# Second mixer of a two-layer network: gate chain, convolutions and SiLU products in other places of the steps

**Profile.** The page is one execution under the profiler, slowest core; times in us unless marked ns, Lnnn a source line. Parts: engine busy times, 40 slices in busy tenths (PEclk is TensorE's granted clock), DMA queues, the critical chain, the costliest instruction groups (busy, mean ns, idle before and its releaser), DMA issues.

```text
span 5288.2 us, 70746 instructions; the slowest of 8 cores (5271.8 to 5288.2 us)
## 1 busy us (share of the span) xinstructions
PE 4927.4 (93%) x24650; PEld 2322.7 (44%) x25136; DVE 1832.1 (35%) x3003; ACT 1586.4 (30%) x3159; POOL 866.0 (16%) x1085
## 2 busy tenths in 40 slices
PE   6999999899998999999999999996778769999999
PEld 3444444344444444444444444443334334444444
DVE  1222222465665222222222222226687742222222
ACT  2111121255554121121111112116676632222221
POOL 1000000244444000000100000012444430000000
PEclk9999999999999999999999999998898889999999
DMA  9533444422223854444731111141122153111111
GB/s 171 95 88 86 90 85 104 136 77 75 80 81 114 191 107 91 94 99 100 180 112 52 52 48 48 56 120 47 57 73 72 69 171 112 52 48 48 48 56 48
DMA packets 130148, 467.44 MB, mean 88 GB/s; under 512 B 18072, under 2 KB 30376, under 8 KB 127016
## 3 DMA queue, kind: packets, MB, share of 16 engines
q1 hardware_dynamic: 89224, 313.93, 17.7%
q0 software_dynamic: 40576, 148.94, 15.9%
HBM read 445.56 MB, written 166.25 MB: 116 GB/s over the span
## 4 chain that ended last, share of the span: by engine, by line
PE 80%; DVE 6%; issue 4%; DMA 4%; ACT 3%; POOL 1%; SPq 1%; another core or an unknown queue 0%; DVEq 0%; ACTq 0%; POOLq 0%
PE PA L505 22%; PE PB L510 22%; PE PC L528 22%; PE PC L1266 2%; PE PA L814 2%; PE PD L196 1%; PE PB L628 1%; DMA stage<-e_w_out 1%; PE PB L717 1%; DMA xld<-hA 1%; DMA hA<-xres 1%; PE PA L710 1%; PE PB L648 1%; PE PA L754 1%; DVE tA L1697 1%
## 5 line engine op out<-in xcount | busy, mean ns | idle before, releaser
L505 PE MATMUL PA<-xnT,wg 128*128 128x512 bf16 x5506 | 1322.2, 380 | 17.5 <-DMA wg<-ffn_wgu 7.0
L510 PE MATMUL PB<-xnT,wg 128*128 128x512 bf16 x5515 | 1320.7, 380 | 6.0
L528 PE MATMUL PC<-wd,hT 128*128 128x512 bf16 x5520 | 1218.1, 380 | 20.0 <-DMA wd<-ffn_wd 13.6
L430 ACT ACTIVATE sil<-PA 128x512 f32<-128x512 f32 x704 | 419.9, 596 | 2622.6 <-PE PA L505 2548.5
L460 DVE TENSOR_TENSOR hT<-sil,PB 128x512 bf16<-128x512 f32 x704 | 484.1, 688 | 1861.2 <-PE PB L510 1819.2
L528 PEld LDWEIGHTS PC<-wd,hT 128*128 128x128 bf16 x5632 | 551.1, 98 | 681.8 <-issue 19.2
L510 PEld LDWEIGHTS PB<-xnT,wg 128*128 128x128 bf16 x5632 | 551.0, 98 | 666.0 <-issue 2.1
L505 PEld LDWEIGHTS PA<-xnT,wg 128*128 128x128 bf16 x5632 | 545.9, 98 | 650.1 <-issue 17.6
L164 POOL TENSOR_SCALAR ms<-ss 128x1 f32<-128x1 f32 x224 | 52.5, 235 | 3285.9 <-ACT xnt L158 2820.0
L472 DVE SCALAR_TENSOR_TENSOR xres<-PC,xres 128x512 f32<-128x512 f32 x256 | 176.7, 691 | 1007.6 <-PE PC L528 897.2
L158 ACT ACTIVATE xnt<-xld 128x1024 bf16<-128x1024 f32 x192 | 201.2, 1048 | 165.1 <-DMA xld<-hA 138.3
(11 more groups left out here) (270 smaller groups left out, 4017.4 us busy)
## 6 DMA issues: line engine op xcount, KB each, us to landing
hA<-xres SPq DMA_DIRECT2D x96, 512.0 KB, 2.8
xld<-hA SPq DMA_DIRECT2D x96, 512.0 KB, 4.6
xres<-hA SPq DMA_DIRECT2D x96, 512.0 KB, 4.0
wgu_bf<-ffn_wgu POOLq DMA_DIRECT2D x24, 1408.0 KB, 15.9
hB<-xres SPq DMA_DIRECT2D x64, 512.0 KB, 2.9
xld<-hB SPq DMA_DIRECT2D x64, 512.0 KB, 4.7
xres<-hB SPq DMA_DIRECT2D x64, 512.0 KB, 4.4
wg<-wgu_bf POOLq DMA_DIRECT2D x30, 1024.0 KB, 19.1
```

Source lines behind the costliest of these rows:

```text
L430: act.activation(V.sil[idx % 2][:, :], V.Q[idx % 2][:, :], AF.Silu).then_inc(*V.S["silu"].tick(n))
L505: ins = pe.matmul(V.Q[idx % 2][:, :], w[:, k, 0, c], xnT[:, k, :], start=(k == 0), stop=(k == 7))
L510: ins = pe.matmul(V.Q[2 + idx % 2][:, :], w[:, k, 1, c], xnT[:, k, :], start=(k == 0), stop=(k == 7))
L528: ins = pe.matmul(V.Q[4 + dh][:, :], V.hT[:, f, j * 128:(j + 1) * 128], V.wd[:, f, dh * 512:(dh + 1) * 512], start=(f == 0), stop=(f == NF ...
```

**Timings so far.**

| step of the tile | us | PE busy | DVE busy | ACT busy | granted clock |
|---|---|---|---|---|---|
| first, 3903.77 to 3924.27 | 20.50 | 16.48 | 11.94 | 11.79 | 1.00 |
| second, 3924.27 to 3943.90 | 19.63 | 17.30 | 16.84 | 19.12 | 1.00 |
| third, 3943.90 to 3966.43 | 22.53 | 15.32 | 20.25 | 13.05 | 0.85 |
| fourth, 3966.43 to 3986.00 | 19.57 | 15.61 | 17.69 | 14.03 | 0.83 |

**Task.**

```python
def odd_mixer(hn, w_in, ...):                       # hn: [8, 4096, 1024]
    ly, lx, mu, mv, mo, mi, mf = split_cols(hn @ w_in, ODD_SPLITS)
    lxc = causal_dwconv(f32(lx), ...)               # 4 taps
    lru = rg_lru(lxc, ...) * jax.nn.gelu(f32(ly))
    mc = jax.nn.silu(causal_dwconv(f32(mu), ...)).reshape(B, S, ML_HEADS, ML_DH)
    q = jnp.einsum('bshi,hij->bshj', mc, f32(ml_wq))
    k = jnp.einsum('bshi,hij->bshj', mc, f32(ml_wk)) * (ML_DH ** -0.5)
    hm = mlstm(q, k, f32(mv)..., f32(mi) + f32(ml_bi), f32(mf) + f32(ml_bf))
    hm = head_rms(jax.nn.sigmoid(f32(mo))... * hm).reshape(B, S, -1) * f32(ml_norm_w)
    return jnp.concatenate([lru, hm], axis=-1).astype(hn.dtype) @ w_out

def reference(x, ...):
    h = x
    for layer in range(2):
        h = h + 0.5 * swiglu(rmsnorm(h, ...), ...)
        hn = rmsnorm(h, ...)
        h = h + (even_mixer(hn, ...) if layer % 2 == 0 else odd_mixer(hn, ...))
        h = h + 0.5 * swiglu(rmsnorm(h, ...), ...)
    return rmsnorm(h, final_norm)
```

**Change tried.** The gate chain of VectorE moves from the end of a tile's second step into its third, ahead of the convolution of the recurrent branch. The heads' convolutions are shared out over the steps as two, one, none and one, where it was one each. The gates' product comes after the other inputs of the first step. In a tile's second step ScalarE's tanh comes first, ahead of the copies. VectorE's SiLU product comes sooner in its list: ahead of the scan, or in the second step right behind it.

```diff
-MCONV = {0: [0], 1: [1], 2: [2], 3: [3]}
+MCONV = {0: [0, 1], 1: [2], 2: [], 3: [3]}
...
     if c != 3:
+        u.append(("lx", s + 5))
+        u += [("mu", 4 * (t + 1) + h) for h in MU[c]]
         if c == 0:
             u.append(("gg", 4 * (t + 1)))
-        u.append(("lx", s + 5))
-        u += [("mu", 4 * (t + 1) + h) for h in MU[c]]
...
         if c == 1:
+            if heads:
+                tanh(heads[0])
             chunk_copies(s)
...
-        if heads:
+        if heads and c != 1:
             tanh(heads[0])
...
+        if len(convs) > 1:
+            mtap(convs[1])
         if 4 <= s + 9 < V.NG + more:
             norm_rstd_pool(V, pool, p, s + 9)
...
         if chunk:
             mask(s)
+        if heads and c != 1:
+            silu(heads[0])
         for x in early[:1]:
             take(x)
         if 0 <= s - 1 < 4 * V.NT:
             scan(s - 1)
+        if heads and c == 1:
+            silu(heads[0])
         for x in early[1:]:
             take(x)
         if c != 1 and 1 <= s <= V.NG:
             fac(s - 1)
-        if heads:
-            silu(heads[0])
...
         if c == 1 and 1 <= s <= V.NG:
             fac(s - 1)
+        if c == 2 and 0 <= t + 1 < V.NT:
+            gates(t + 1)
...
-        if c == 1 and 0 <= t + 1 < V.NT:
-            gates(t + 1)
```

**Outcome.** Change in run time: -0.41%.

The changed kernel took 5264.7 us in the median of five executions (5263.86 to 5560.47); beside them the kernel before took 5286.67 us (5280.85 to 5533.26). Executions in which a die ran at a lower clock are left out of the ratios, and where only such a profile exists, the four cores of the other die alone are read. The ratio is 0.9959, 95% interval 0.9941 to 0.9976: about 22 us (13 to 31) faster. The profiled execution took 5264.46 us.

What follows compares the result with a forecast made beforehand. In the second mixer TensorE, busy 80%, loses time mostly waiting for VectorE's in-order queue. Terms 3 + 1.5 + 0.5 = 5 us a tile, over seven tiles 35: 5285 - 35 = 5250 us, range 5222 to 5286.

Steps and rivals of the forecast that it cites:

- The gates' product is worth 3.6 us a tile, and a second convolution in the first step eats it.: First step, second mixer: 3.6 us a tile of wait removed, a 2.5 us convolution added before the sums; expected to cancel.
- The chain's move gives 3 us a tile net: Second mixer: third step opens about 5.2 us sooner, fourth about 2.2 us later; net near 3 us a tile.
- The shorter wait gives back 1.5 us a tile of clock.: TensorE's granted clock, fallen to 0.85 and 0.83 in the last two steps, partly recovers: 1.5 us a tile.
- Sooner tanh and SiLU products save half a microsecond.: TensorE's 32.5 us of waits for mcb: earlier products save perhaps half a microsecond a tile.
- The way to the other side: GpSimd's taps wait, later work comes late, VectorE's two crowded steps cost TensorE 2 us more a tile than given: 5300 us.

**Why the prediction held in its total and not in its terms.**

The forecast was 35 us faster (5250 us, range 5222 to 5286); the kernel became about 22 us faster, ratio 0.9959 with an interval of 0.9941 to 0.9976, at 5264.7 us. That the total came near is luck: the gain came from the part that was forecast to give nothing, and the part that was to give most, the chain's move with the convolutions, cost 2.8 us a tile on top of it.

**The main cause is the gates' product behind the other inputs.** Moved alone, it gave a ratio of 0.9959 (0.9945 to 0.9972), as much as the whole change, and shortened a tile from 87.74 to 83.42 us, where the whole change gives 84.03. TensorE's input products take turns in two PSUM banks, and each waits until the bank of the one before the last has been read. VectorE reads the gates' bank only after a scan and after factors that wait for GpSimd (in one tile it came to it at 3914.41 us, and TensorE had then stood still for 3.56 us), so in the old order the second input behind the gates waited 3.6 us a tile for it, while the recurrence behind that input needed neither. In the new order the next product that wants this bank comes after the recurrence, and what is left of the wait is about half a microsecond.

Less idle time is the smaller part of what this order gave. With the gates' product alone TensorE was idle 1.3 us a tile less (18.5 to 17.2) and busy 3.0 us less (69.2 to 66.2) with the same matmuls, while its granted clock over a tile rose from 0.88 to 0.92. In the first step its idle time fell by 1.8 us, as two other waits of half a microsecond came up, and its busy time by 1.6 (17.2 to 15.6), the clock there rising from 0.90 to 1.00; in the third step the wait for the sums grew by 0.9. The same stretch of seven tiles, on one core each: the kernel before, the gates' product moved alone, the chain moved alone, the whole change (TensorE's busy time is the second number, its clock the share behind the brackets):

```profile
3626.62:4242.30 615.68, 485.82 (x2600) 235.88 (x2598) 456.50 (x895) 411.97 (x792) 262.30 (x274) 0.88 0.18 63
...
3646.20:4230.15 583.95, 463.58 (x2600) 227.16 (x2598) 454.36 (x895) 410.36 (x792) 260.69 (x274) 0.92 0.19 66
...
3636.45:4245.04 608.59, 474.50 (x2600) 234.17 (x2598) 461.66 (x895) 413.79 (x792) 255.24 (x274) 0.89 0.18 63
...
3636.22:4224.23 588.01, 472.96 (x2599) 235.53 (x2598) 463.43 (x894) 412.55 (x792) 250.17 (x274) 0.90 0.18 66
```

**Term by term.** The forecast had four.

- *"The gates' product is worth 3.6 us a tile, and a second convolution in the first step eats it."* The first half was too small: alone it gave 4.3 us, 3.4 in the first step and 1.6 in the second, less 0.7 in the third. The second half was about right in the waits: with the whole change the second step's wait for the sums (VectorE's additions to the residual, which free the bank of the next scores) rose from 0.5 to 4.0 us in the third to seventh tile. But the step itself grew by 1.6 us only, since its wait for `mcb`, the SiLU product that the heads read, was gone (2.2 us a tile before). So the two did not cancel: the first step became 3.4 us shorter and the second 1.6 longer. The failed step was to set this down as a cancelling pair and to look for the gain elsewhere.
- *"The chain's move gives 3 us a tile net", 5.2 us won in the third step and 2.2 lost in the fourth.* It missed, and its own figures (a chain of 5.2 us in place of a convolution of 2.6) leave 2.6 on each side, not 2.2 and 3. With the chain alone moved, a tile fell by 0.77 us: the third step by 5.8 us, as forecast from 5.2, but the fourth grew by 5.7, with a head's convolution still in the third. With the convolutions moved as well the tile was 88.57 us, 0.83 more than before. In the whole change the third step fell by 5.9 us and the fourth grew by 4.0, where 2.2 had been forecast. One part of the miss is the chain's length: it was priced at the 5.22 us of its old place, and took 7.94 in the new one, beside GpSimd's products.
- *"The shorter wait gives back 1.5 us a tile of clock."* Its size came out, and its reason did not. With the chain alone moved, TensorE's busy time in a tile fell by 1.5 us (69.2 to 67.7), but its idle time grew by 0.8 (18.5 to 19.4 on the cores with all matmuls shown) where it was to fall by 3: the wait was not shorter, it had moved into the fourth step, and the low clock with it (third step 0.83 to 0.97, fourth 0.89 to 0.80). In the whole change the third step's granted clock rose from 0.83 to 0.99 and the fourth's fell from 0.89 to 0.76; busy time fell by 1.5 us there too. But the gates' product alone took off 3.0, so what was done besides took about 1.5 back. The mean clock hides this, 0.88 before and 0.89 after over a tile, as it counts the clock of idle time too.
- *"Sooner tanh and SiLU products save half a microsecond."* It was mis-sized: with them put back, the whole change takes 86.26 us a tile, so there they are worth 2.2. But with chain and convolutions in their old places they are worth 0.16. They mend what the other moves spoil.

**Where the forecast gain went.** In tile times, mean of the first seven: the gates' product gives 4.3 us; chain and convolutions on top of it cost 2.8 (83.42 to 86.26); the SiLU places give 2.2 of that back (84.03). So the chain, the convolutions and the SiLU places together cost 0.6 us in each of these seven tiles, 0.9 less idle time and 1.5 more busy time at a lower clock (0.92 to 0.89); over the whole stage (691.1 and 690.7 us) they give and cost nothing. VectorE has the same work in a tile, and TensorE needs its sums in every step: taking 5 us out of the second step's queue put them into the third's. The waits for the sums over 3700 to 4300 us were 38.4 us before and 60.6 after.

**The way to the other side** named in the prediction, VectorE's two crowded steps holding TensorE up, did act (second and fourth step, 1.6 and 4.0 us longer), but the first and the third gave 9.3 us together. Whether GpSimd's later taps had a part in it was not separated.

What stays open: the gates' product gave 1.6 us in the second step beyond its own wait. There the wait for mcb fell by 0.8 us a tile and the granted clock rose from 0.92 to 0.96; which of the two came first was not separated. Four versions cannot be ranked by their times: the whole change, the same with the chain behind the convolution, the gates' product alone, and the gates' product with tanh and SiLU have stages of 688.9 to 691.4 us, and the last was timed once. The smaller differences of tile times, 0.8 us and below, rest on one profile of each kernel, in part from different chips.

**What to carry to other kernels.**

In an in-order queue, put the product whose buffer is read latest last, ahead of work that uses other buffers. Do not price such a wait by its length alone: here other waits took back about half of it (idle time fell by 1.3 us a tile), and the matmuls took 3.0 us less at a higher clock. Moving a block of a second engine's work from one step to another is a gain only if the step that receives it has slack ahead of the thing the first engine waits for; price both steps, and the block by what runs beside it in the new place. When a change has several parts, a term that is forecast to cancel deserves its own run first.

**What the runs showed of the hardware.**

VectorE instructions with both inputs in SBUF are slowed by GpSimd's tensor products beside them. In the changed kernel's second mixer, a scan of 4x128 took 0.386 us alone and 1.184 beside one (medians over eight cores), and a convolution tap of the recurrent branch 0.751 against 1.332. The scores' mask, whose large input comes from PSUM, took 0.678 against 0.683. This agrees with the Trainium skill, "SBUF — State Buffer", section "Who interferes with whom": a VectorE instruction with two SBUF inputs contends with a GpSimd one that reads SBUF, and one with at most one SBUF input, outside the two-port modes, does not. So the small size of an instruction is no protection: the four scans of the chain took 3.04 us instead of 1.35.

A mean of the granted clock is no measure of what the clock costs. It is 0.89 from 3700 to 4300 us before and after, and over seven tiles on one core each 0.88 and 0.90; yet the same matmuls (2600, one less in the last count) kept TensorE busy for 485.82 us before, 463.58 with the gates' product alone and 472.96 with the whole change. A mean over time also counts the clock of idle time, so compare the busy times of equal matmuls.
